# Attention: rotary queries and values of all heads from two token-major chunks ahead of the heads

## What was changed

For each layer two chunks now stand between the last Fourier group and the heads: one with the rotary query weights of all eight heads (512 columns, four tiles of the contraction), one with the value weights of all eight heads (1024 columns, two tiles). The latents are the stationary operand and the weights the moving one, so that the results have tokens on the partitions, 512 columns to a product. VectorE rotates the queries there with the turned cosine table (one multiplication, then two pairs of a multiplication and an addition, for each of the two token tiles); TensorE turns the rotated queries back in eight transposes within head 0, and VectorE and ScalarE split them. A head's own chunk falls to 6 blocks (768 columns; only these are loaded), queries and keys are split by one copy and one subtraction of 512 columns, and the values are read from the y buffers. The products with the rotary keys contract over 64 rows instead of 128. The loop over heads 2 to 7 of layer 1 on TensorE is written out.

```diff
+HEAD_COLS = (QT + CT) * P
+def half_columns(g, h):
     o = g % PER_LAYER if isinstance(g, int) and g < B2_MIX else -1
-    if o == L_FMIX:
-        return HALF // 4
-    return HALF // 2 if L_HEAD <= o < L_OUT and (o - L_HEAD) % 2 == 0 else HALF
+    if L_HEAD <= o < L_OUT and (o - L_HEAD) % 2 == 0:
+        return ((0, QT * P), (QT * P, CT * P))[h]
+    return h * HALF, HALF // 4 if o == L_FMIX and h else HALF
+def loaded_columns(g):
+    o = g % PER_LAYER if isinstance(g, int) and g < B2_MIX else -1
+    return HEAD_COLS if L_HEAD <= o < L_OUT and (o - L_HEAD) % 2 == 0 and o != L_HEAD + 2 else CH
...
-        qn_hi, qn_lo, qr_hi, qr_lo = (st[:, i * T:(i + 1) * T] for i in range(4))
-        kn_hi, kn_lo, vv_hi, vv_lo = (st[:, i * T:(i + 1) * T] for i in range(4, 8))
+        qk_hi, qk_lo = (st[:, i * T:(i + 2) * T] for i in (0, 2))
         kr_hi, kr_lo = u_hi, u_lo
+        head_slot = slot_of(L_HEAD) * CH
+        turn_cos = sc[:, 3 * T:4 * T]
+        def free_columns(t):
+            return t[:, head_slot + HEAD_COLS:head_slot + HEAD_COLS + BLK]
+        def rotated(tt):
+            return (sc[:, 0:BLK], rs)[tt][:, 0:BLK]
+        def qr_pairs(i):
+            if i:
+                return st[:, 4 * T:6 * T], st[:, 6 * T:8 * T]
+            return free_columns(w_hi), free_columns(w_lo)
+        def qr_bank(i):
+            return (1, 3)[i]
+        def v_bank(i):
+            return (3, 4, 1, 5)[i]
+        def v_heads(t, i):
+            of = t[:, (8 + i // 2 * 4) * T:(12 + i // 2 * 4) * T].rearrange("p (h c) -> p h c", h=4)
+            return of[:, :, i % 2 * P:(i % 2 + 1) * P]
...
-                pe.matmul(bank(4), pairs, sc[:, 3 * T:4 * T], start=True, stop=True).then_inc(kr_sum, 1)
+                pe.matmul(bank(4), pairs, sc[:, 3 * T:4 * T], start=True, stop=True)
+                for tt in range(2):
+                    o = pe.transpose(bank(4, T + tt * P, P), rope[:, tt * P:(tt + 1) * P], ident)
+                o.then_inc(cos_ps, 1)
+                if l == 0:
+                    finish_rows(2)
+                def lat_tok(k, tt):
+                    at = k * T + tt * P
+                    return lat_hi[:, at:at + P], lat_lo[:, at:at + P]
+                for tt in range(2):
+                    for k in range(QT):
+                        if tt == 0 and k % 2 == 0:
+                            half(G + L_QR, k // 2)
+                        o = mm3(bank((5, 0)[tt], 0, BLK), lat_tok(k, tt), wb(slot_of(L_QR), 4 * k, BLK),
+                                k == 0, k == QT - 1)
+                o.then_inc(weights_used, 1)
+                for i in range(4):
+                    if i == 0:
+                        half(G + L_V, 0)
+                        pe.wait_ge(t_l, 8 * l + GROUPS)
+                    elif i == 1:
+                        pe.wait_ge(kr_l, l + 1)
+                        pe.wait_ge(cos_in, l + 1)
+                    elif i == 2:
+                        pe.wait_ge(z_ready, 16 * l + GROUPS)
+                    else:
+                        pe.wait_ge(qr_rot, 2 * l + 1)
+                    for k in range(CT):
+                        if i == 0 and k == 1:
+                            half(G + L_V, 1)
+                        o = mm3(bank(v_bank(i), 0, BLK), lat_tok(QT + k, i % 2),
+                                wb(slot_of(L_V), 8 * k + 4 * (i // 2), BLK), k == 0, k == CT - 1)
+                    o.then_inc(weights_used if i == 3 else v_ps, 1)
+                seq_dft(GROUPS - 1)
                 def project(h, first):
@@ -946,26 +1020,24 @@
                     par = slot_of(G + L_HEAD)
                     half(g, 0)
                     if first:
-                        pe.wait_ge(lat_l, 6 * (l + 1))
-                        pe.wait_ge(z_ready, 16 * l + GROUPS)
+                        pe.wait_ge(qr_rot, 2 * (l + 1))
                     def lat(k):
                         return lat_hi[:, k * T:(k + 1) * T], lat_lo[:, k * T:(k + 1) * T]
                     blocks(par, bank(0), lat, range(QT), True, True)
-                    blocks(par, bank(0, T), lat, range(QT), True, True, QT)
-                    if first and l == 0:
-                        finish_rows(2)
                     half(g, 1)
-                    if not first:
-                        pe.wait_ge(v_l, 8 * l + h)
-                    for k in range(CT):
-                        mm3(bank(1), wb(par, 8 + k), lat(QT + k), k == 0, k == CT - 1)
-                    for tt in range(2):
-                        for k in range(CT):
-                            o = mm3(bank(1, T + tt * P, P),
-                                    tuple(t[:, tt * P:(tt + 1) * P] for t in lat(QT + k)),
-                                    wb(par, 10 + k), k == 0, k == CT - 1)
+                    for k in range(QT, QT + CT):
+                        o = mm3(bank(0, T), wb(par, k), lat(k), k == QT, k == QT + CT - 1)
                     o.then_inc(weights_used, 1)
+                def turn_queries():
+                    pe.wait_ge(v_l, 4 * l + 3)
+                    for i in range(4):
+                        for tt in range(2):
+                            o = pe.transpose(bank(qr_bank(i // 2), i % 2 * T + tt * P, P),
+                                             rotated(tt)[:, i * P:(i + 1) * P], ident)
+                    o.then_inc(qr_ps, 1)
...
-                    pe.wait_ge(v_l, 8 * l + h + 1)
                     if not first:
                         pe.wait_ge(y_mul, 16 * l + GROUPS + h)
                     for k in range(2):
-                        o = mm3(bank(4), (vv_hi[:, k * P:(k + 1) * P], vv_lo[:, k * P:(k + 1) * P]),
+                        at = (GROUPS + h) * T + k * P
...
-                    blocks(par, bank(2), a_ops, range(8, 16), False, True).then_inc(weights_used, 1)
-                    pe.wait_ge(q_l, 3 * (8 * l + h) + 3)
                     if first:
-                        pe.wait_ge(kr_l, l + 1)
+                        blocks(par, bank(2), a_ops, range(8, 12), False, False)
+                        turn_queries()
+                        blocks(par, bank(2), a_ops, range(12, 16), False, True).then_inc(weights_used, 1)
+                    else:
+                        blocks(par, bank(2), a_ops, range(8, 16), False, True).then_inc(weights_used, 1)
+                    pe.wait_ge(q_l, 8 * l + h + 1)
+                    if first:
+                        pe.wait_ge(v_l, 4 * l + 4)
+                        pe.wait_ge(qr_l, 2 * (l + 1))
+                    of_pair = slice(h % 2 * ROPE, (h % 2 + 1) * ROPE)
+                    qr = [t[of_pair, h // 2 % 2 * T:(h // 2 % 2 + 1) * T] for t in qr_pairs(h // 4)]
                     for qt in range(2):
                         s = slice(qt * P, (qt + 1) * P)
-                        mm3(bank(5, qt * T), (qn_hi[:, s], qn_lo[:, s]), (kn_hi, kn_lo), True, False)
-                        o = mm3(bank(5, qt * T), (qr_hi[:, s], qr_lo[:, s]), (kr_hi, kr_lo),
+                        mm3(bank(5, qt * T), (qk_hi[:, s], qk_lo[:, s]), (qk_hi[:, T:2 * T], qk_lo[:, T:2 * T]),
+                            True, False)
+                        o = mm3(bank(5, qt * T), (qr[0][:, s], qr[1][:, s]), (kr_hi[of_pair, :], kr_lo[of_pair, :]),
...
-                if l == 0:
-                    for h in range(HEADS):
-                        head(h, h == 0, h == 1)
-                else:
-                    head(0, True)
-                    head(1, False, True)
-                    with pe.Fori(2, HEADS) as h:
-                        head(h, False)
+                for h in range(HEADS):
+                    head(h, h == 0, h == 1)
...
-                ac.wait_ge(kr_sum, l + 1)
+                ac.wait_ge(cos_ps, l + 1)
+                ac.copy(turn_cos, bank(4, T)).then_inc(cos_in, 1)
                 ac.copy(kr_hi, bank(4)).then_inc(kr_h, 1)
+                def values(i):
+                    if i == 3:
+                        ac.wait_ge(weights_used, G + L_V + 1)
+                    else:
+                        ac.wait_ge(v_ps, 3 * l + i + 1)
+                    ac.copy(v_heads(y_hi, i), bank(v_bank(i), 0, BLK).rearrange("p (h c) -> p h c", h=4)).then_inc(v_h, 1)
+                after(G + L_QR, G + L_QR)
+                for i in range(4):
+                    values(i)
+                after(G + L_V, G + L_V)
...
-                    ac.copy(qn_hi, bank(0)).then_inc(q_h, 1)
-                    ac.copy(kn_hi, bank(1)).then_inc(q_h, 1)
-                    ac.wait_ge(qr_rot, 8 * l + h + 1)
-                    ac.copy(qr_hi, sc[:, 3 * T:4 * T]).then_inc(q_h, 1)
-                    if h == 0:
+                    ac.copy(qk_hi, bank(0, 0, 2 * T)).then_inc(q_h, 1)
+                    after(g, g0)
+                    if not first:
+                        turned(h - 1)
+                    else:
+                        ac.wait_ge(qr_ps, l + 1)
+                        for i in range(2):
```

(109 more changed lines are left out.)

## What the kernel has to compute

```python
q = (_rmsnorm(cq, q_norm[l]) @ w_q_b[l]).reshape(B, S, 8, 128 + 64)
q_nope, q_rope = q[..., :128], _apply_rope(q[..., 128:], cos_q, sin_q)
kv = (_rmsnorm(ckv, kv_norm[l]) @ w_kv_b[l]).reshape(B, S, 8, 128 + 128)
k_nope, v = kv[..., :128], kv[..., 128:]
k_rope = _apply_rope(k_r, cos, sin)          # one, shared by all heads
# per head: softmax((q_nope k_nope^T + q_rope k_rope^T) * scale) @ v, times silu(z_a)

def _apply_rope(x, cos, sin):
    x1, x2 = split in halves of 32
    return concat([x1 * cos - x2 * sin, x2 * cos + x1 * sin])
```

## The kernel as it stood

| what | value |
|---|---|
| median of 3 executions | 2078.98 us (2078.85 to 2079.06) |
| profiled execution, its own time | 2077.31 us |
| its span | 2075.3 us |
| TensorE (PE) busy | 2028.3 us, 98% of the span |
| VectorE (DVE) busy | 1409.5 us, 68% |
| ScalarE (ACT) busy | 926.9 us, 45% |
| 295 to 311 us (heads, layer 0): PE, DVE busy, DMA share | 16.00 us, 14.42 us, 0.90 |
| 681.9 to 695.8 us (one head, layer 1): PE, DVE, ACT busy | 13.46 us, 10.83 us, 7.78 us |
| granted TensorE clock | 0.998 |

### Profiler output for the unedited kernel

One profiled execution on the slowest core, in us unless ns is written; L12 is line 12 of the kernel. 1 busy time (PEld: TensorE's weight loads), 2 busy tenths in 40 slices (PEclk: granted clock), 3 DMA queues, 4 the chain that ended last, 5 costly groups with the idle time before them and its releaser, 6 DMA issues.

```text
span 2075.3 us, 35011 instructions
## 1 busy us (share of the span) xinstructions
PE 2028.3 (98%) x13385; PEld 1810.9 (87%) x13385; DVE 1409.5 (68%) x1967; ACT 926.9 (45%) x1390; POOL 35.0 (2%) x69
## 2 busy tenths in 40 slices
PE   5999999999999999999999999999999999999998
PEld 2789998779999988999999998888888888888886
DVE  5458898785787768898997555566456556545655
ACT  3344455364635544434346334454344434434443
POOL 0000000000000000000000000000000000000000
PEclk9999999999999999999999999999999999999999
DMA  9988888955576663445445555545555555555553
GB/s 375 411 331 313 332 319 318 352 234 198 193 286 231 234 225 143 163 183 181 166 180 183 203 182 184 201 166 195 189 196 186 188 198 183 194 189 190 194 185 140
DMA packets 64404, 462.41 MB, mean 223 GB/s; under 512 B 7264, under 2 KB 7808, under 8 KB 8368
## 3 DMA queue, kind: packets, MB, share of 16 engines
q1 hardware_dynamic: 55712, 400.01, 52.0%
q0 software_dynamic: 8592, 61.00, 7.9%
HBM read 458.85 MB, written 2.13 MB: 222 GB/s over the span
## 4 chain that ended last, share of the span: by engine, by line
PE 69%; DVE 7%; ACT 2%; issue 1%; DVEq 0%; ACTq 0%
PE ps L564 17%; PE ps L565 17%; PE ps L566 17%; PE ps L581 11%; PE ps L582 6%; DVE w_lo L1780 2%; DVE area L1817 1%; DVE st L1800 1%; ACT w_hi L1228 0%; PE ps L612 0%; ACT sc L1485 0%; DVE X L2287 0%; ACT sc L1491 0%; DVE grow L2388 0%; DVE area L2388 0%
## 5 line engine op out<-in xcount | busy, mean ns | idle before, releaser
L1780 DVE TENSOR_TENSOR w_lo<-raw,w_hi 128x1024 fp32r<-128x1024 f32 (+1 forms) x642 | 753.7, 1205 | 369.6 <-ACT w_hi L1228 367.5
L1228 ACT CAST w_hi<-raw 128x1024 fp32r<-128x1024 f32 (+2 forms) x642 | 640.3, 1036 | 452.6 <-PE ps L566 451.7
L564 PE MATMUL ps<-a,w_lo 128*128 128x256 f32 (+1 forms) x1888 | 538.9, 285 | 4.0 <-DVE sc L2054 1.2
L565 PE MATMUL ps<-a,w_hi 128*128 128x256 f32 (+1 forms) x1888 | 534.1, 283 | 0.0
L566 PE MATMUL ps<-a,w_hi 128*128 128x256 f32 (+1 forms) x1888 | 533.0, 282 | 0.0
L564 PEld LDWEIGHTS ps<-a,w_lo 128*128 128x128 f32 x1888 | 356.4, 189 | 26.5 <-issue 23.8
L581 PE MATMUL ps<-a,w_hi 128*128 128x512 f32 x1024 | 358.7, 393 | 0.4 <-DVE a L1902 0.4
L566 PEld LDWEIGHTS ps<-a,w_hi 128*128 128x128 f32 x1888 | 356.4, 189 | 0.0
L565 PEld LDWEIGHTS ps<-a,w_hi 128*128 128x128 f32 x1888 | 355.0, 188 | 0.5 <-issue 0.5
L582 PE MATMUL ps<-a,w_lo 128*128 128x256 f32 x1024 | 287.1, 280 | 0.0
L564 PE MATMUL ps<-w_hi,y_lo 128*128 128x512 f32 x720 | 281.3, 391 | 0.0
(11 more groups left out here) (284 smaller groups left out, 2344.5 us busy)
## 6 DMA issues: line engine op xcount, KB each, us to landing
raw<-in_stream SPq DMA_DIRECT2D x331, 1024.0 KB, 4.8
area<-in_ada POOLq DMA_DIRECT2D x50, 1024.0 KB, 5.5
area<-in_ada SPq DMA_DIRECT2D x38, 1024.0 KB, 8.4
grow<-in_ada SPq DMA_DIRECT2D x8, 1024.0 KB, 7.3
area<-in_rows POOLq DMA_DIRECT2D x4, 1024.0 KB, 5.0
X<-in_x SPq DMA_DIRECT2D x1, 2048.0 KB, 8.9
grow<-row_scratch POOLq DMA_DIRECT2D x2, 1024.0 KB, 8.0
grow<-in_rows POOLq DMA_DIRECT2D x2, 1024.0 KB, 4.7
```

The lines of the kernel that those rows point to most:

```text
L564: pe.matmul(o, w[1], a[0], start=first, stop=False, skip_group_check=shared)
L565: pe.matmul(o, w[0], a[1], start=False, stop=False, skip_group_check=shared)
L1228: ac.copy(to, raw[:, bass.ds((g % RAW) * CH + at, n)]).then_inc(hi_ready, 1)
L1780: ve.tensor_tensor(to, raw[:, bass.ds((g % RAW) * CH + at, n)], hi.bitcast(F32), ALU.subtract).then_inc(lo_ready, 1)
```

## On the chip

Change in run time: +0.55%.

The changed kernel took 2090.1 us (median of 6 executions, 2086.91 to 2092.68) where the kernel before took 2078.79 us beside it (6 executions, 2077.06 to 2079.06). The ratio is 1.0055, with a 95% interval of 1.0044 to 1.0066: 11.3 us slower.

The account below looks back on a forecast made before the run. The prediction took the heads to be held by the VectorE and ScalarE chain in layer 1 and by nearly gapless VectorE in layer 0. Heads save 27 us, entries give back 18 us: net -9 us, 2070 us, range 2059 to 2079 us.

Parts of the forecast that it names:

- the longer entry to the heads: Before the first gate, VectorE's rotation, value subtractions and splits take some 16 us where 7 stood: 9 us lost per layer.
- the heads' gain: In the heads' loop, VectorE loses 1.7 us a head in layer 1, about 2.1 in layer 0: 27 us saved.
- The work that leaves VectorE: Layer 1's loop loses rotation and subtractions 0.6 us, half a split 0.6, values' copy and subtraction 0.55; layer 0 about 2.1.
- without gaps before: In layer 0, at 14.5 us a head, VectorE was said to have hardly a gap.
- The last of the seven periods: Seven head periods in each layer were all counted at the full gain: 12 + 15 = 27 us saved.
- The strongest way to a slower time: Entry's serial VectorE work costs 12 us per layer, heads gain only 1.3 us each, ending near 2085 us; slower: 0.14.

## Afterwards

### Why the prediction was wrong

The direction was wrong: 2070 us was forecast, 9 us faster, and the kernel took 2090.1 us, 11.3 us slower.

The first term, the longer entry to the heads, was right in sum. It was put at 9 us a layer, because rotation, value subtractions and splits run one after the other on VectorE before the first gate; the traces show 9.5 us in layer 0 and 9.4 us in layer 1. VectorE's chain was read rightly: from the start of the rotation to the last Fourier output it ran without a gap for 10.2 us in layer 1, where 10.5 us were summed. But it is not the only chain: TensorE's own products fill all but 1.85 us of the new entry, so cutting some 3.4 us of the rotation gave back only 1.0 us, and halving the value products nothing.

The step that failed is the heads' gain: "1.7 us" a head in layer 1 and 2.1 us in layer 0, 27 us for fourteen periods (seven a layer, from one head's output to the next). The measured head fell by 0.93 us in layer 1 (13.89 to 12.96 us) and by 0.7 us in layer 0 (14.63 to 13.93 us); the fourteen periods gave back 8.9 us where 27 us were counted. The work that leaves VectorE was sized about right: its busy time in such a head fell by 2.0 us in layer 1 (10.83 to 8.87 us) and by 1.9 us in layer 0 (12.92 to 11.06 us). What failed is that the head's length would follow it. In layer 0 VectorE was also not without gaps before, as the forecast had it: it stood idle for 1.58 of 14.50 us a head, nearly all of it waiting for ScalarE.

The main cause of the slower time, the one that turns a tie into a loss, is a cost that the forecast didn't have: the rotary products of the scores went from 128 to 64 rows of contraction and stand between products of 128 rows. At each change of the number of rows two products in a row start 0.21 to 0.23 us after the one before them instead of 0.12 us. Four changes a head lengthen the 12 score products from 1.44 to 2.08 us. With these products over all 128 rows (each head's scores then take in another head's rotary queries) the kernel took 2079.57 us, 10.5 us less than the changed kernel and the same as the kernel before (ratio 1.0002, 0.9992 to 1.0011), and a head of layer 1 took 12.21 us: 1.68 us less than before. That this is the 1.7 us forecast is in part luck, as the path isn't the one forecast: TensorE still waits 1.4 us a head for the softmax, and VectorE 0.7 us for the attention product. In layer 0 a head took 13.37 us, 1.26 us less than before, so there the forecast of 2.1 us was too large by another 0.8 us, gaps aside; VectorE waits 1.1 to 1.2 us a head there for the attention product. Over the fourteen periods this kernel gave back 16.5 us, so the gaps are 7.6 us of the 18.1 us that the heads fell short, and they lengthen the first heads too.

The second cause is that the forecast followed the loop through VectorE only and didn't ask which TensorE products stand in it once VectorE is relieved. The loop now goes from softmax to transposes, through the second half of the gate's products, the scores and the attention product, and back to VectorE, whose output, gate, split and subtraction (3.5 us) stand ahead of the next softmax. The products taken out of a head stood ahead of the transposes, in the shadow of the softmax, and what was saved there beyond VectorE's gain became a wait of TensorE, 1.3 to 1.4 us in nearly every head. Twelve idle products of 256 columns put back there cost nothing in the repeated heads (12.96 us a head for 12.96 us in layer 1); the same twelve behind the transposes cost 1.42 us a head, and the kernel took 2112.33 us. With the transposes moved to the end of the gate's products, out of that wait, the kernel took 2083.08 us, a head fell to 12.22 us in layer 1 and 12.83 us in layer 0 with the gaps still there, and in layer 1 the loop went back to VectorE, as the forecast had described it. The two remedies together were not run.

A smaller part is a miscount. The last of the seven periods of each layer was counted like the others, but TensorE makes as many products in it before as after and is busy throughout (12.51 of 12.55 us in layer 0 and 13.29 of 13.29 us in layer 1 before). It fell by 0.3 and 0.0 us, where 2.1 and 1.7 us were counted.

So the account is: 18.9 us lost at the two entries, about 9 us won in the heads behind the first, 2.1 us lost in the first heads, 12.1 us in the traces against 11.3 us between the medians. About 1.5 us of the 2.1 us are TensorE's clock, which was granted at 0.50 (1.2 GHz) for some 3 us of layer 0's first head in the changed kernel's trace and at 1.00 there before; the forecast had no such term. Of the products moved, the share that stood in the shadow was free where it was, and is paid in the entry, where TensorE has little to wait for.

The strongest way to a slower time was named with its main parts: an entry of 12 us a layer and heads that gain only 1.3 us, ending near 2085 us. The second half of that came true, more strongly than it was put, and for a reason that it didn't name.

### What to carry to other kernels

Before products are moved out of a repeated step, mark in the trace which of them lie between the last link of another engine and the next one: only those cost time there, and the others are free until the wait behind them is used up. Follow the loop through every engine with the change made, the order within the step included, as relieving one engine hands the loop to another. When a product is made smaller in rows to save nothing but storage or weights, count the changes of shape that it puts between its neighbours; a padded product can be the cheaper one (here 128 rows were 10.5 us cheaper, in a form that doesn't keep the results; one that does was not run).

### What the hardware showed that was not expected

Products of 256 columns with 64 rows in the stationary operand are no faster than those with 128: both start 0.11 to 0.12 us after the one before them when that has the same number of rows. The change from one number of rows to the other costs about 0.2 us, spread over two products (0.21 and 0.23 us from start to start instead of 0.12 us), in both directions; 16 heads with four changes each made about 10.5 us. The Trainium skill, "TensorEngine Tiling (Array Packing)", section "Tiling Modes", says that "Changing tiling mode (not just tile) drains the TensorE", without a time; this trace agrees, with the 0.2 us as the measured price: at a change the load of the next stationary operand no longer starts 0.12 us ahead of its product, but with it. The Trainium skill, "TensorE: Matmul & The Clock Gate", section "Why this matters for your kernels", says that a single product with few rows of contraction takes as long as a full one, for 32 rows; the 0.11 us between two products of 64 rows here agrees with that.

Products of 512 columns started 0.23 us apart, products of 256 columns 0.12 us and of 128 columns 0.11 us: from 256 to 128 columns hardly anything is saved, so the value products of 128 columns, twelve a head before, cost nearly as much as twelve of twice the width.
